# Stick-breaking attention by pairs of heads, its sum taken by parts in units of 512 keys

## What was changed

An item is now a block of queries and a pair of heads (g). Its keys are cut into units of at most 512 keys, the later keys first; there are 16 items and 24 units. The scores of a head use its own 64 rows of the queries and keys, with no padding. Only A is made; it is masked and scanned in place by one instruction for each head (product, then the larger of that and `seen`, which is 1 where a key isn't seen), and the scan of a second unit begins with the last value of the first. The products R themselves are turned and multiplied by `sb_dv`, the difference of the values of neighbouring keys, and the value of the last token of the block (`sb_last`) is added at the end, which is a summation by parts. `sb_dv` and `sb_last` are new work of the projection stage, with constants that GpSimd builds. TensorE's order is: transposes of n, scores of n + 2, values of n - 1. The gate row is made by groups of 32 rows and summed by a further product; weight splits begin at other units.

Most removed lines stand in the kernel above and are left out here.

```diff
 def stage_stick_projection(nc, k):
     p = k.place
-    k.sb_v = p("sb_v", [P, NT, 256], 128)
+    raw = p("sb_v_raw", [P, NT, 256], 176)
+    k.sb_dv = p("sb_v_steps", [P, NT, 256], 128)
     k.sb_gT = [p(f"sb_gT_{g}", [P, T], kb) for g, kb in enumerate((116, 124))]
-    k.sb_k = p("sb_keys_padded", [P, 4, T], 192)
-    padded = Steps(k, "sb_keys_padded")
-    jobs = token_jobs(k.c_vgc, 0, 256, lambda i: k.sb_v[:, i, :])
+    k.sb_seen = p("sb_not_strict", [P, T], 216)
+    k.sb_group_rows = p("sb_group_rows", [P, P], 221)
+    k.sb_last = k.small[:, 0:16]
+    step, carry_in = p("step_matrix", [P, P], 220), p("carry_in_matrix", [P, P], 220.5)
+    built = Steps(k, "stick_constants")
+    jobs = token_jobs(k.c_vgc, 0, 256, lambda i: raw[:, i, :])
     for g in range(2):
         jobs += feature_jobs(k.c_vgc, 256 + g * P, k.sb_gT[g], "silu", "act")
     split = {k.c_vgc: SplitWeights(nc, k, k.c_vgc, (136,))}
     proj = Projection(nc, k, "stick_proj", jobs, split=split)
+    stepped, step_st, last_mm, last_st = (k.sem(f"stick_{n}") for n in ("steps", "steps_stored", "last_rows", "last_rows_stored"))
     with nc.Block() as block:
...
+            mark = lambda ins: pool.wait_ge(built.sem, built.mark(ins))
+            mark(pool.memset(step[:, :], 0.0))
...
+            def steps(n):
+                tiles = slice(2 * n, 2 * n + 2)
+                bank = k.banks[:, 4 + n, :]
+                nc.tensor.matmul(bank, step[:, :], raw[:, tiles, :], start=True, stop=False)
+                if n:
+                    ins = nc.tensor.matmul(bank, carry_in[:, :], raw[:, 2 * n - 1:2 * n + 1, :], start=False, stop=True)
+                else:
+                    ins = nc.tensor.matmul(bank[:, 256:512], carry_in[:, :], raw[:, 0, :], start=False, stop=True)
+                ins.then_inc(stepped, 1)
             proj.pe_split_jobs(pe, 0, 4)
-            for j in range(4, len(jobs)):
+            for j in range(4, 10):
                 proj.pe_split_jobs(pe, j, j + 1)
+            pe.wait_ge(built.sem, 13)
+            pe.wait_ge(proj.stored["act"], 4)
+            pe.wait_ge(proj.stored["dve"], 4)
+            for n in range(4):
+                steps(n)
+            for j in range(10, len(jobs)):
+                proj.pe_split_jobs(pe, j, j + 1)
+            pe.wait_ge(proj.stored["act"], 5)
+            for g in range(2):
+                for i in range(NT):
+                    c = NT * g + i
+                    ins = nc.tensor.matmul(k.banks[:, 0, c:c + 1], raw[:, i, g * P:(g + 1) * P], k.ident[:, P - 1:P], start=True, stop=True)
+            ins.then_inc(last_mm, 1)
         @block.vector
         def _(dve):
             split[k.c_vgc].split_dve(dve)
             run_stores(nc, proj, dve, "dve")
+            for n in range(4):
+                dve.wait_ge(stepped, n + 1)
+                nc.vector.tensor_copy(k.sb_dv[:, 2 * n:2 * n + 2, :], k.banks[:, 4 + n, :].rearrange("p (i f) -> p i f", i=2)).then_inc(step_st, 1)
+            dve.wait_ge(last_mm, 1)
+            nc.vector.tensor_copy(k.sb_last, k.banks[:, 0, 0:16]).then_inc(last_st, 1)
 def stage_stick_attention(nc, k):
     p = k.place
...
+    A = [p(f"sb_rest_{n}", [P, 2, 512], kb) for n, kb in enumerate((136, 140, 144))]
+    RT = [p(f"sb_restT_{n}", [P, 2, 4, P], kb) for n, kb in enumerate((88, 92, 148))]
+    items = [(i, g) for i in range(NT) for g in range(2)]
+    units = [(m, c) for m, (i, g) in enumerate(items) for c in ((1, 0) if i >= 4 else (0,))]
+    N = len(units)
+    last = [n for n, (m, c) in enumerate(units) if c == 0]
     s = lambda n: k.sem("sb_" + n)
...
+    z_mm, rest, scanned, t_mm, rt_st, pv, o_done = s("z"), s("rest"), s("scanned"), s("turned"), s("restT"), s("out"), s("out_stored")
...
+    ada_gate = [p(f"ada_gate_weights_{q}", [P, KB, 512], kb) for q, kb in enumerate((56, 40))]
+    grouped = p("gate_row_groups", [P, 512], 164)
+    SPLITS = ((k.split_out[0], 6, 2), (k.split_out[1], 10, 1), (k.split_kv, 20, 2))
+    GROUPS, SUMS = {13: 0, 17: 1}, {15: 0, 19: 1}
...
+    gate_bank = k.banks[:, 7, :]
     sc = DK ** -0.5
...
+    def blocks(n):
+        m, c = units[n]
+        i = items[m][0]
+        return i - 3 if c else min(i + 1, 4)
     def z(n):
...
+        return k.banks[:, 2 * (n % 2):2 * (n % 2) + 2, 0:blocks(n) * P]
+    def out(m):
+        return k.banks[:, 6, 0:P]
     with nc.Block() as block:
         @block.sync
         def _(sp):
+            k.w.load_up_to(sp, k.c_out[1])
             sp.dma_start(k.gate_row[:, :], k.b_ada[0, 2 * D:3 * D].partition_broadcast(P)).then_inc(bias_in, 16)
...
+            for q in range(2):
+                sp.dma_start(ada_gate[q][:, :, :], k.w_ada[0][:, 2 * D + q * 512:2 * D + (q + 1) * 512].rearrange("(k p) n -> p k n", p=P)
+                             ).then_inc(gate_in[q], 16)
+            sp.wait_ge(gate_mm, 1)
             k.w.load_up_to(sp, k.c_kv)
...
             def sigmoids(n):
...
                 act.wait_ge(z_mm, n + 1)
                 if n >= 2:
...
+                    act.wait_ge(scanned, 2 * (n - 1))
+                if n >= 3:
+                    act.wait_ge(t_mm, n - 2)
+                nc.scalar.activation(A[n % 3][:, :, 0:blocks(n) * P], z(n), ACT.Sigmoid, scale=-sc).then_inc(rest, 1)
+            def turned_rest(n):
+                act.wait_ge(t_mm, n + 1)
+                if n >= 3:
+                    act.wait_ge(pv, n - 2)
+                nc.scalar.activation(RT[n % 3][:, :, 0:blocks(n), :], k.banks[:, 4:6, 0:blocks(n) * P].rearrange("p h (j t) -> p h j t", t=P),
+                                     ACT.Copy).then_inc(rt_st, 1)
             sigmoids(0)
+            sigmoids(1)
             for n in range(N):
...
+                if n + 2 < N:
+                    sigmoids(n + 2)
+                turned_rest(n)
                 for split, first, each in SPLITS:
                     if first <= n < first + KB // each:
+                        if split is k.split_kv and n == first:
+                            act.wait_ge(gate_mm, 2)
                         split.split_act(act, blocks=range(each * (n - first), each * (n - first) + each))
+                if n in GROUPS:
+                    act.wait_ge(gate_mm, GROUPS[n] + 1)
+                    act.wait_ge(gate_sum, GROUPS[n])
+                    nc.scalar.activation(grouped[:, :], gate_bank, ACT.Copy).then_inc(grouped_st, 1)
         @block.tensor
         def _(pe):
             def scores(n):
...
+                m, c = units[n]
+                i, g = items[m]
                 if n >= 2:
...
+                    pe.wait_ge(rest, n - 1)
+                for hh in range(2):
+                    rows = slice(64 * hh, 64 * hh + 64)
+                    ins = nc.tensor.matmul(z(n)[:, hh, :], k.sb_qT[rows, g, i * P:(i + 1) * P],
+                                           k.sb_kT[g][rows, 512 * c:512 * c + blocks(n) * P], start=True, stop=True)
                 ins.then_inc(z_mm, 1)
+            def turn(n):
+                if n:
+                    pe.wait_ge(rt_st, n)
+                for hh in range(2):
+                    pe.wait_ge(scanned, 2 * n + hh + 1)
+                    for j in range(blocks(n)):
+                        ins = nc.tensor.transpose(k.banks[:, 4 + hh, j * P:(j + 1) * P], A[n % 3][:, hh, j * P:(j + 1) * P], k.ident[:, :])
+                ins.then_inc(t_mm, 1)
             def values(n):
...
+                m, c = units[n]
+                i, g = items[m]
+                first, end = n == 0 or units[n - 1][0] != m, c == 0
+                if first and m:
+                    pe.wait_ge(o_done, m)
+                pe.wait_ge(rt_st, n + 1)
+                for j in range(blocks(n)):
+                    for hh in range(2):
+                        f = (2 * g + hh) * 64
+                        ins = nc.tensor.matmul(out(m)[64 * hh:64 * hh + 64, :], k.sb_dv[:, 4 * c + j, f:f + 64], RT[n % 3][:, hh, j, :],
+                                               start=(first and j == 0), stop=(end and j == blocks(n) - 1))
                 ins.then_inc(pv, 1)
...
+            def gate_groups(q):
                 pe.wait_ge(gate_in[q], 16)
+                pe.wait_ge(gate_done, q)
                 for b in range(KB):
...
+                    rows = slice(32 * (b % 4), 32 * (b % 4) + 32)
+                    ins = nc.tensor.matmul(k.banks[rows, 7, :], k.cact[:, b:b + 1].to_broadcast([P, 32]), ada_gate[q][:, b, :],
+                                           start=(b < 4), stop=(b >= 4))
                 ins.then_inc(gate_mm, 1)
+            def gate_summed(q):
+                pe.wait_ge(grouped_st, q + 1)
+                nc.tensor.matmul(gate_bank, k.sb_group_rows[:, :], grouped[:, :], start=True, stop=True).then_inc(gate_sum, 1)
             scores(0)
             scores(1)
...
+            for n in range(N):
+                turn(n)
+                if n + 2 < N:
+                    scores(n + 2)
                 if n:
                     values(n - 1)
...
+                if n in GROUPS:
```

(126 more changed lines are left out.)

22 lines of the change are left out of this document (removed).

## The program it belongs to

```python
def stick_breaking_attn(q, k, v):            # SB_BLOCK is 128
    scale = dh ** -0.5
    for i in range(t // SB_BLOCK):
        n_keys = (i + 1) * SB_BLOCK
        ...
        z = jnp.einsum('bhtd,bhsd->bhts', q_blk, k_blk).astype(jnp.float32) * scale
        strict = s_pos < t_pos
        log_beta = jax.nn.log_sigmoid(z)
        log_1m_beta = jnp.where(strict, jax.nn.log_sigmoid(-z), 0.0)
        between = lax.cumsum(log_1m_beta, axis=3, reverse=True) - log_1m_beta
        weights = jnp.where(strict, jnp.exp(log_beta + between), 0.0)
        outs.append(jnp.einsum('bhts,bhsv->bhtv', weights.astype(v.dtype), v_blk))
    return jnp.concatenate(outs, axis=2)
...
        o_c = merge_heads(o_c) * jax.nn.silu(gc)
```

## Where the time went without the edit

| what | us |
|---|---|
| median of 3 runs (1315.2 to 1323.35) | 1320.08 |
| the profiled execution | 1317.9 |
| its span, slowest core | 1316.2 |
| TensorE busy | 1111.5 (84%) |
| VectorE busy | 628.2 (48%) |
| ScalarE busy | 460.6 (35%) |
| GpSimd busy | 143.5 (11%) |

### One profiled run, no edit

The page is one execution under the profiler, slowest core; times in us unless marked ns, Lnnn a source line. Parts: engine busy times, 40 slices in busy tenths (PEclk is TensorE's granted clock), DMA queues, the critical chain, the costliest instruction groups (busy, mean ns, idle before and its releaser), DMA issues. The chain is left out here.

```text
span 1316.2 us, 16611 instructions; the slowest of 8 cores (1289.0 to 1316.2 us)
## 1 busy us (share of the span) xinstructions
PE 1111.5 (84%) x6450; PEld 897.3 (68%) x6450; DVE 628.2 (48%) x1238; ACT 460.6 (35%) x971; POOL 143.5 (11%) x181
## 2 busy tenths in 40 slices
PE   0479999979999989897788999878996799555997
PEld 0438789968999879555567888853575558555963
DVE  0670257363028542459965755463779542103320
ACT  0860243464123552235622323123666241102310
POOL 2000030000011002103742121200000000000100
PEclk9989999989998998899998999867888898877999
DMA  8800200022200020442021104520011110994982
GB/s 261 252 1 0 64 1 1 1 65 65 64 1 1 1 65 1 110 167 55 1 68 48 34 18 117 147 90 0 1 64 65 66 62 2 286 223 68 284 262 94
DMA packets 93878, 104.63 MB, mean 79 GB/s; under 512 B 34252, under 2 KB 60300, under 8 KB 93800
## 3 DMA queue, kind: packets, MB, share of 16 engines
q1 hardware_dynamic: 62120, 102.00, 25.3%
q10 hardware_dynamic: 31616, 1.56, 1.6%
q0 software_dynamic: 64, 0.02, 0.0%
HBM read 102.92 MB, written 0.64 MB: 79 GB/s over the span
## 5 line engine op out<-in xcount | busy, mean ns | idle before, releaser
L451 PE MATMUL banks<-chunk_hi,h_hi_at 128*128 128x256 f32 (+1 forms) x384 | 118.9, 310 | 3.6 <-DVE chunk_lo L549 2.6
L452 PE MATMUL banks<-chunk_lo,h_hi_at 128*128 128x256 f32 (+1 forms) x384 | 117.1, 305 | 0.0
L453 PE MATMUL banks<-chunk_hi,h_lo 128*128 128x256 f32 (+1 forms) x384 | 117.1, 305 | 0.0
L2621 PE MATMUL banks<-ffn_inT,weights_at 128*128 128x130 f32 x704 | 84.2, 284 | 36.0 <-DVE ffn_conv L2634 28.4
L2621 PEld LDWEIGHTS banks<-ffn_inT,weights_at 128*128 128x128 f32 x704 | 83.8, 200 | 36.3 <-issue 36.3
L451 PE MATMUL banks<-h_hi_at,chunk_hi 128*128 128x512 f32 x224 | 90.2, 403 | 5.2 <-DVE chunk_lo L549 3.1
L452 PE MATMUL banks<-h_lo,chunk_hi 128*128 128x512 f32 x224 | 88.3, 394 | 0.0
L453 PE MATMUL banks<-h_hi_at,chunk_lo 128*128 128x512 f32 x224 | 88.2, 394 | 0.0
L451 PEld LDWEIGHTS banks<-chunk_hi,h_hi_at 128*128 128x128 f32 x384 | 75.3, 196 | 8.4 <-DVE chunk_lo L549 3.0
L452 PEld LDWEIGHTS banks<-chunk_lo,h_hi_at 128*128 128x128 f32 x384 | 75.3, 196 | 2.5
L453 PEld LDWEIGHTS banks<-chunk_hi,h_lo 128*128 128x128 f32 x384 | 75.1, 196 | 2.6
(11 more groups left out here) (459 smaller groups left out, 2396.3 us busy)
## 6 DMA issues: line engine op xcount, KB each, us to landing
weights_at<-in_w_in SPq DMA_DIRECT2D x13, 2048.0 KB, 10.8
weights_at<-in_w_up SPq DMA_DIRECT2D x22, 1024.0 KB, 11.8
ada_weights<-in_w_ada SPq DMA_DIRECT2D x4, 2048.0 KB, 27.6
weights_at<-in_w_out SPq DMA_DIRECT2D x4, 2048.0 KB, 20.8
weights_at<-in_w_down SPq DMA_DIRECT2D x4, 2048.0 KB, 10.5
x_tiles<-in_x SPq DMA_DIRECT2D x2, 2048.0 KB, 14.0
ada_gate_weights<-in_w_ada SPq DMA_DIRECT2D x2, 2048.0 KB, 17.0
x_ring<-in_x SPq DMA_DIRECT2D x8, 512.0 KB, 4.1
```

The lines of the kernel that those rows point to most:

```text
L451: nc.tensor.matmul(out, a_hi, b_hi, start=start, stop=False)
L452: nc.tensor.matmul(out, a_hi, b_lo, start=False, stop=False)
L453: return nc.tensor.matmul(out, a_lo, b_hi, start=False, stop=stop)
L2621: ins = nc.tensor.matmul(bank(n), w[:, b, c0:c0 + P], k.hnT[:, b, :], start=(b == 0), stop=(b == KB - 1))
```

## Forecast, written ahead of the run

The prediction took VectorE as the old limit and a TensorE-ScalarE loop as the new: about 136 us of stage against 95 plus 4, 11 us back ahead of it, net 26, of which 20 kept: 1300 us, range 1282 to 1319.

## Timing with the edit

Run time went down by 2.7%.

The changed kernel takes 1281.70 us, median of 4 runs (1281.37 to 1284.89), against 1318.57 us for the kernel before with one more run than the three of the table. The ratio is 0.9726 with a 95% interval of 0.9683 to 0.9770, so 30 to 42 us less, 36.9 by the medians. 1300 us had been predicted.

The account below looks back on a forecast made before the run.

Parts of the forecast that it names:

- VectorE holds the stage: Attention stage of the kernel before: VectorE sets the pace, busy 113.70 of 132 us, a full item starting every 5.85 us.
- The new limit is a loop: Attention stage after, TensorE and ScalarE: transposes 1.38, scores 1.98, sigmoid 1.03, copy about 1.03 us, waits 0.3; 5.7 us without overlap.
- The two heads' score products overlap in separate row halves: Scores on TensorE: overlap held likelier, a full unit 4.8 us instead of 5.7, net gain 26 us instead of 10.
- A full unit takes 4.8 us with the overlap, the loop sums to 95 us, with 4 for the gate row: Attention stage: twelve full units and four of each smaller width, plus gate row, against some 136 us before; 37 us go.
- 20 us of the 26 are kept, for waits in the small units: Whole kernel: of the net 26 us gain with overlapping heads, 20 us kept, allowing for waits in small units.
- 11 us come back ahead of the stage: TensorE before the stage: 7.5 products for the value steps at 0.99 us each, sixteen for last rows, about 4 us.
- Weight splits on ScalarE fall into the loop: Slower case: about 1.1 us a unit in sixteen units, 18 us, with heads not overlapping; 1328 us, slower chance 0.06.

## Review

### Why the prediction came true in its direction and not in its size

The kernel took 1281.7 us where 1300 was predicted, a gain of 36.9 us and not of 20, at the lower end of the predicted range (1282 to 1319). The main cause of the gain: in the kernel before VectorE, with TensorE close behind, held the attention stage (busy 115.1 and 112.5 us of 137), and the change made both lighter (62.4 and 73.6 us of 92). It took nearly half of VectorE's work away, let the products of the two heads lie side by side on TensorE, and kept the value products out of the path between one unit's scores and the next. The stage went from 137.5 to 90.5 us, 47.0 less. At 2.4 GHz a full unit (two heads, 512 keys) goes by in 4.19 us, where an item with as many scores took 5.85.

No part alone gives this. By the profile's busy times TensorE's 112.5 us and VectorE's 115.1 us of work would each by itself fill more than 90.5 us. With both heads' scores made in the same row half the changed kernel lost 24.5 of the 47 us, with a useless product and copy added on VectorE 23.1, and with the value products issued ahead of the scores, as in the kernel before, 27.3. A part of each of these is TensorE's clock, which fell with them, so they don't add up. The kernel before with its multiplication cut to one column lost 11.4 us of stage, for 19 us less work on VectorE. The gate row, made by groups of rows, took 8 us off TensorE's work, and its share of the gain was not isolated.

Point by point:

- "VectorE holds the stage": right, with TensorE not far behind. It was busy 113.7 of 132 us against 108.2, and TensorE's waits for it fell from 24.1 to 1.3 us.
- "The new limit is a loop: transposes of a unit, scores two units on, their sigmoid, the copy of the turned unit, and only then the next transposes": right, and shown from three sides. With the value products put between transposes and scores the period grew by their own 1.03 us. With the value products slower but outside the loop (1.58 in place of 1.09 us) it stayed at 4.20. With the scores ahead of the transposes the stage fell by 10.6 us more.
- "The two heads' score products overlap in separate row halves": right. They take 1.13 us, and 1.98 us when both are put in one half. The Trainium skill says under "TensorE: Matmul & The Clock Gate", section "Part 3: Packing small matmuls — row/col tiling", that matmuls placed in different tiles of the array run concurrently; the traces agree, with a factor of 1.75 for two halves in f32.
- "A full unit takes 4.8 us with the overlap, the loop sums to 95 us, with 4 for the gate row": these terms of the sum were mis-sized. A full unit takes 4.19 us and the stage 90.5, not 99. The eight transposes were priced at the 1.38 us of the kernel before; they take 1.02 from start to start. The weight loads of their second half waited 0.31 us there for VectorE's copy of the second bank (kernel before, core 3, in the middle of the transposes that start at 664.17 us):

```profile
664.89 0.42 PEld L1406 LDWEIGHTS banks<-ident,sb_weight 128*128 128x128 f32 x4 [0.31 <-DVE sb_weightT L1442]
```

Sigmoid and copy follow each other every 0.92 us, not 1.03. The gate row cost about 1 us and not 4: on core 3 the transposes around its two groups of products start 4.53 and 4.74 us apart, and around its two sums 4.19. The stage before lasted 137.5 and not 136 us, which adds 1.5 us. Together 10 us.
- "20 us of the 26 are kept, for waits in the small units": the step that failed. The first six small units did lose 3 to 4 us (21.4 us on core 5 and 23.1 us on core 3, where the sum has 18.8), at 1.2 GHz. But the rest of the stage was so much shorter that the whole came out below the sum, and none of the 6 us was needed.
- "11 us come back ahead of the stage": 8.7 us by the start of the stage, with 6.0 for the steps of the values and 3.8 for the last rows on TensorE. Near enough, 2 us too much.
- Not foreseen: the stage now ends on GpSimd, whose last weight splits run until about 642.2 us (core 5) while the last value products start at 639.2. The step to the next stage takes 3.4 us where it took 1.0, so that costs 2.4 us.
- The sum of these misses, 10 + 6 + 2 - 2.4, is 16 us; with it the forecast of -20 us becomes -36, against the measured -36.9.
- "Weight splits on ScalarE fall into the loop", the way to 1328 us: it didn't happen. A unit with two splits (1.10 us together) takes 4.19 us, like one without, since they run beside the next transposes.

### What to carry to other kernels

When one engine's work is cut, look for the ring that binds next, a chain of steps over several engines in which each waits for the one before and the first waits for the last. Write it down as a sum of starts, not of durations: here 1.02 + 1.18 + 0.92 + 1.07 us for transposes, scores, sigmoid and copy, over two engines neither of which was busy all the time. Only what lies in that ring is worth speeding up, and what is kept out of it is nearly free: the same value products cost 1.03 us a full unit in one place of the issue order, and in the other nothing changed when they took half as long again. Prices taken from the old kernel may hold its waits, so read them from a stretch where the engine isn't held up. And look at what an edit did take off: a multiplication cut to one column kept half of its time.

### What the runs showed of the hardware

- Beside GpSimd's two-input splits a VectorE instruction took 0.8 to 1.0 us longer, however small it was. Two scans of 512 keys with both inputs in SBUF took 2.46 us beside a quiet GpSimd and 4.08 to 4.36 us beside the splits, and a multiplication of one column 0.16 and 0.97 to 1.04 us. The kernel after, core 5, has the same for two scans of 128 keys, first quiet, then beside the splits:

```profile
576.57 0.73 DVE L1488 TENSOR_TENSOR_SCAN sb_rest<-sb_rest,sb_not_strict 128x128 f32<-128x128 f32 x2
...
583.24 2.25 DVE L1488 TENSOR_TENSOR_SCAN sb_rest<-sb_rest,sb_not_strict 128x128 f32<-128x128 f32 x2
```

The Trainium skill says under "GPSIMD Engine Reference", section "1. Specifications", that GpSimd shares its SBUF interfaces with VectorE and that contention comes with VectorE instructions in a 2-port perf mode or with two SBUF inputs; the traces agree for the scans and the multiplications. So VectorE's price of a step depends on what GpSimd does at that time, and many small steps suffer most.
- TensorE's granted clock fell and rose within the stage, and differently in each kernel. In all of them it falls to 1.2 GHz about the start of the stage; it stayed there for 10 to 20 us in the kernel after and for about 35 us with both heads in one row half. Over the stage it was 0.96 before, 0.89 after and 0.77 with the values ahead of the scores, where transposes behind a wait of 2.04 us took 1.90 in place of 1.09 us.
- What that costs can be read from the cores of one execution, which do the same work and differ in the clock. The kernel after, the stage on core 7 and on core 6:

```profile
548.70:635.90 87.20, 69.89 (x564) 40.39 (x564) 61.80 (x65) 50.90 (x75) 43.36 (x28) 0.94 0.40 126
...
551.90:643.70 91.80, 76.30 (x564) 44.54 (x564) 59.91 (x65) 50.97 (x75) 42.18 (x28) 0.86 0.39 119
```

At a granted clock of 0.94 and 0.86, that is 10.5 and 25.7 us at 1.2 GHz, and a stage of 87.2 and 91.8 us: 0.30 us for each us. With the values ahead of the scores it is 0.35 (111.7 us of stage with 40.2 us at 1.2 GHz, 121.5 with 68.0), with one head's values after the other's 0.44 (90.5 us with 16.3, 95.0 with 26.6), and with the scores ahead of the transposes 0.17 (78.5 us with 11.0, 79.9 with 19.2). With both heads in one row half TensorE spent 27 us more at 1.2 GHz than in the kernel after, and with the values ahead of the scores 33 us more (medians of the cores). By the three higher rates that is an estimated 8 to 12 and 10 to 15 us, which about covers what was measured, 24.5 and 27.3 us, beyond the 15 and the 15 to 19 us summed at 2.4 GHz. So a microsecond put into the ring cost more than itself. No run changed the clock alone.
- Sixteen matmuls of value products took 1.09 us when neighbours alternate between the two column halves, 1.58 us when all of one half come first, and 1.96 us in the kernel before, where an item uses one half only.
